# Cross-attention projections reordered: memory keys and values behind the output projection, queries last

### What is the reference?

```python
def hybrid_mixer(h, ...):
    ...
    return y.astype(h.dtype) @ w_out                      # 512x1024 by 1024x1024

def memory_cross_attention(h, mem, mem_norm, w_mq, w_mkv, mq_norm, mk_norm, w_mo):
    mem_h = rms_norm(mem, mem_norm)                       # 256 memory tokens
    q = rms_norm((h @ w_mq).reshape(B, T, MEM_HEADS, MEM_HEAD_DIM), mq_norm)
    k, v = jnp.split(mem_h @ w_mkv, 2, axis=-1)
    k = rms_norm(k.reshape(B, M, MEM_HEADS, MEM_HEAD_DIM), mk_norm)
    ...

for l in range(DEPTH):
    h = rms_norm(x, mix_norm[l])
    x = x + hybrid_mixer(h, ...)
    h = rms_norm(x, xattn_norm[l])
    x = x + memory_cross_attention(h, mem, ...)
    h = rms_norm(x, ffn_norm[l])
    x = x + peer_ffn(h, ...)
```

### What does the change do?

The pairs of the weight stream are numbered in the new order (output, keys, values, queries); their place in the packed weights stays, so that SyncE looks it up. The memory's load and norm move ahead: its two tiles are transposed behind chunks 4 and 5 of the first half of the output projection, in banks 4 to 7. The keys' and values' products follow the output projection without a barrier, and the four transposes of X's tiles stand behind chunks 1, 3, 5 and 7 of the first value group. The queries' products come last. The residual counts its tiles in a new semaphore, residual_added, which frees banks for the keys' products and releases ScalarE's squares one tile at a time. The barriers S_OUT1 and S_NORM2 are gone.

```diff
--- before.py
+++ after.py
...
                     sp.dma_start(gates_dram[t].rearrange("p i c -> p (i c)").rearrange("p (r n) -> p r n", n=2 * P),
                                  zeros.rearrange("p (o n) -> p o n", o=1).to_broadcast([P, NEXP_HI // 2, 2 * P])).then_inc(gates_zeroed, 16)
-                with nc.sync.Fori(MIX_GROUPS // 2, N_PAIRS) as q:
+                for q, at in PACKED_AT.items():
+                    for s in range(2):
+                        sp.wait_ge(w_free[s], l * N_PAIRS + q + 1)
+                        sp.dma_start(wring[:, s].rearrange("p c n -> p (c n)"), w_layer[at, s]).then_inc(w_loaded[s], 16)
+                with nc.sync.Fori(PAIR_MO, N_PAIRS) as q:
                     for s in range(2):
                         sp.wait_ge(w_free[s], l * N_PAIRS + q + 1)
...
                         last = nc.tensor.transpose(PS[:, 2 * (k % 2) + c // 4, (c % 4) * P:(c % 4 + 1) * P],
                                                    hn[:, k % 2, c * P:(c + 1) * P], ident)
                     last.then_inc(transposed, 1)
+
+            def transpose_tile(k, bank0):
+                pe.wait_ge(hn_ready, k + 1)
+                for c in range(DC):
+                    last = nc.tensor.transpose(PS[:, bank0 + c // 4, (c % 4) * P:(c % 4 + 1) * P],
+                                               hn[:, k % 2, c * P:(c + 1) * P], ident)
+                last.then_inc(transposed, 1)
 
             def parts_product(bank_ap, a_hi, a_lo, b_hi, b_lo, first, final):
 
...
                                          w_hi[:, c % WCHUNKS, 0:cols], w_lo[:, c % WCHUNKS, 0:cols], c == 0, c == DC - 1)
                 return product
 
-            def out_projection(q, x0, ring):
+            def out_projection(q, x0, ring, after_chunk=None, second_free=None):
                 for s in range(2):
                     weight_group(DC * (2 * q + s), NT, token_tile(s * NT, (x_hi, x_lo), 512, ring), gemm_done,
-                                 x_chunk=None if s else lambda c: x0 + c + 1)
+                                 free=second_free if s else None, x_chunk=None if s else lambda c: x0 + c + 1,
+                                 after_chunk=None if s else after_chunk)
 
             def row_sums(base, lhsTs, squares):
                 for i, lhsT in enumerate(lhsTs):
...
                 fox_values(NT * FH - 1)
                 fox_output(NT - 1)
                 stage_end(pe, l, S_FOX)
-                out_projection(PAIR_OUT, XP_OUT, ring_out1)
-                stage_end(pe, l, S_OUT1)
-
-                norm_transposes(NT, NT)
-                norm_transposes(2 * NT, MT)
-                stage_end(pe, l, S_NORM2)
+
+                def memory_transposes(c):
+                    if c in (4, 5):
+                        transpose_tile(N_MEM + c - 4, 4 + 2 * (c - 4))
+
+                out_projection(PAIR_OUT, XP_OUT, ring_out1, after_chunk=memory_transposes,
+                               second_free=lambda m: (gained, N_MEM + MT))
+
+                for s in range(2):
+                    weight_group(DC * (2 * PAIR_MK + s), 4, channel_tile(s * 4, (mem_hi, mem_lo), MEM), xg_done,
+                                 free=lambda m: (residual_added, s * 4 + m + 1), x_chunk=lambda c: XP_MEM + c // 2 + 1)
+
+                def query_transposes(c):
+                    if c % 2:
+                        t = c // 2
+                        if t == 0:
+                            pe.wait_ge(xg_stored, 8)
+                        if t >= 2:
+                            pe.wait_ge(gained, N_X + t - 1)
+                        transpose_tile(N_X + t, 4 + 2 * (t % 2))
+
+                for s in range(2):
+                    weight_group(DC * (2 * PAIR_MV + s), MT, token_tile(s * 2, (mem_hi, mem_lo), 512), xg_done,
+                                 free=lambda m: (xg_stored, s * 2 + m + 1), after_chunk=None if s else query_transposes)
                 for s in range(2):
                     weight_group(DC * (2 * PAIR_MQ + s), 4, channel_tile(s * 4, (x_hi, x_lo), SEQ), xg_done,
-                                 x_chunk=None if s else lambda c: XP_MQ + c + 1)
-                for s in range(2):
-                    weight_group(DC * (2 * PAIR_MK + s), 4, channel_tile(s * 4, (mem_hi, mem_lo), MEM), xg_done,
-                                 free=lambda m: (xg_stored, s * 4 + m + 1), x_chunk=lambda c: XP_MEM + c // 2 + 1)
-                for s in range(2):
-                    weight_group(DC * (2 * PAIR_MV + s), MT, token_tile(s * 2, (mem_hi, mem_lo), 512), xg_done,
-                                 free=lambda m: (xg_stored, 8 + s * 2 + m + 1))
+                                 free=lambda m: (gained, N_X + NT) if s else (xg_stored, 8 + m + 1), x_chunk=None if s else lambda c: XP_MQ + c + 1)
                 stage_end(pe, l, S_XPROJ)
                 for i in range(2 * MH):
                     n = SEQ if i < MH else MEM
...
                 fox_out(NT - 1)
                 stage_end(act, l, S_FOX)
                 split_source(x_hi, yT)
+                act.wait_ge(mem_loaded, l * 16 + 16)
+                squares(N_MEM, memx, MT)
+                rstd(N_MEM, MT).then_inc(rstd_ready, MT)
                 split_w(l, PAIR_OUT, 0, LATE, ring=ring_out1)
-                split_w(l, PAIR_OUT, 1, range(DC), ring=ring_out1)
-                split_w(l, PAIR_MQ, 0, EARLY, ring_idle=True)
-                stage_end(act, l, S_OUT1)
-                act.wait_ge(gates_zeroed, 16 * NG)
-                squares(NT, X, NT)
-                act.wait_ge(mem_loaded, l * 16 + 16)
-                squares(2 * NT, memx, MT)
-                rstd(NT, NT + MT).then_inc(rstd_ready, NT + MT)
-                stage_end(act, l, S_NORM2)
-                split_source(x_hi, hT)
+                split_w(l, PAIR_OUT, 1, EARLY, ring=ring_out1)
+                act.wait_ge(gained, N_MEM + MT)
                 for i in range(DC // 2):
                     fn(mem_hi[:, 2 * i:2 * i + 2, :], memT[:, 2 * i:2 * i + 2, :], ACT.Copy).then_inc(x_hi_ready, 1)
-                group_banks = [range(4), range(4, 8), range(8, 12), range(12, 16), range(16, 18), range(18, 20)]
-                for g, banks in enumerate(group_banks):
-                    split_w(l, PAIR_MQ + g // 2, g % 2, LATE)
-                    if g + 1 < len(group_banks):
-                        split_w(l, PAIR_MQ + (g + 1) // 2, (g + 1) % 2, EARLY)
+                split_w(l, PAIR_OUT, 1, LATE, ring=ring_out1)
+                split_w(l, PAIR_MK, 0, EARLY, ring_idle=True)
+                act.wait_ge(gates_zeroed, 16 * NG)
+                for t in range(NT):
+                    act.wait_ge(residual_added, NT + t + 1)
+                    squares(N_X + t, X[:, t:t + 1], 1)
+                    split_w(l, PAIR_MK, 0, LATE[t:t + 1])
+                rstd(N_X, NT).then_inc(rstd_ready, NT)
+                stores = [range(4), range(4, 8), range(8, 10), range(10, 12), range(12, 16), range(16, 20)]
+                for g, banks in enumerate(stores):
+                    if g == 3:
+                        act.wait_ge(gained, N_X + NT)
+                        for c in EARLY:
+                            split_x(x_hi, hT, c)
+                    if g:
+                        split_w(l, PAIR_MK + g // 2, g % 2, LATE)
+                    if g == 3:
+                        for c in LATE:
+                            split_x(x_hi, hT, c)
+                    if g + 1 < len(stores):
+                        split_w(l, PAIR_MK + (g + 1) // 2, (g + 1) % 2, EARLY)
                     for b in banks:
                         act.wait_ge(xg_done, b + 1)
                         if b < 8:
-                            fn(qx[:, b, :], PS[:, b, :], ACT.Copy).then_inc(xg_stored, 1)
-                        elif b < 16:
-                            fn(kx[:, b - 8, :], PS[:, b - 8, 0:MEM], ACT.Copy).then_inc(xg_stored, 1)
+                            fn(kx[:, b, :], PS[:, b, 0:MEM], ACT.Copy).then_inc(xg_stored, 1)
+                        elif b < 12:
+                            fn(vx[:, b % 2, (b - 8) // 2 * 512:((b - 8) // 2 + 1) * 512], PS[:, b - 8, :], ACT.Copy).then_inc(xg_stored, 1)
                         else:
-                            fn(vx[:, b % 2, (b - 16) // 2 * 512:((b - 16) // 2 + 1) * 512], PS[:, b - 16, :], ACT.Copy).then_inc(xg_stored, 1)
+                            fn(qx[:, b - 12, :], PS[:, b - 12, :], ACT.Copy).then_inc(xg_stored, 1)
                 stage_end(act, l, S_XPROJ)
                 split_w(l, PAIR_MO, 0, EARLY, ring=ring_out2, ring_idle=True)
                 act.wait_ge(ss_done, 20 + 2 * MH)
...
         def _(dve):
             v = nc.vector
 
-            def norm(base, src, tiles, gain, dst):
+            def norm(base, src, tiles, gain, dst, bank0=0):
                 def evacuate(t):
                     k = base + t
                     dve.wait_ge(transposed, k + 1)
                     for half in range(2):
```

(40 more changed lines are left out.)

### Where does the old version spend its time?

One profiled execution on the slowest core, in us unless ns is written; L12 is line 12 of the kernel. 1 busy time (PEld: TensorE's weight loads), 2 busy tenths in 40 slices (PEclk: granted clock), 3 DMA queues, 4 the chain that ended last, 5 costly groups with the idle time before them and its releaser, 6 DMA issues.

```text
span 4186.2 us, 56723 instructions
## 1 busy us (share of the span) xinstructions
PE 3915.3 (94%) x18260; PEld 3203.6 (77%) x18260; DVE 2420.0 (58%) x4407; ACT 1553.5 (37%) x2375; POOL 2177.0 (52%) x1722
## 2 busy tenths in 40 slices
PE   7978898999999989999899788989999999899998
PEld 6777667887888878888767766678878888788886
DVE  4456313588942229888654562236989422388886
ACT  3413334333444433333334243343444444333332
POOL 3340252337766647777443403523377676477773
PEclk9988998999999999999999888999999999999999
DMA  3720131144444449999628101211444444599996
GB/s 131 252 80 21 58 114 51 51 161 136 143 151 146 145 165 384 351 356 351 231 102 288 44 21 71 101 51 71 153 133 143 155 144 143 181 381 355 352 353 228
DMA packets 312359, 727.24 MB, mean 174 GB/s; under 512 B 54960, under 2 KB 149264, under 8 KB 306576
## 3 DMA queue, kind: packets, MB, share of 16 engines
q1 hardware_dynamic: 191888, 511.99, 35.7%
q0 software_dynamic: 70464, 139.02, 9.1%
q10 hardware_dynamic: 49856, 74.42, 4.9%
HBM read 605.30 MB, written 119.98 MB: 173 GB/s over the span
## 4 chain that ended last, share of the span: by engine, by line
PE 79%; issue 7%; DVE 5%; POOL 4%; ACT 2%; POOLq 1%; DVEq 1%; DMA 1%; ACTq 0%
PE PS L493 23%; PE PS L494 23%; PE PS L495 23%; POOL w_lo L1922 3%; PE PS L677 1%; PE PS L663 1%; ACT junk L977 1%; PE PS L870 1%; PE PS L681 1%; PE PS L880 1%; DVE hT L1374 1%; PE PS L551 1%; PE PS L487 0%; PE PS L803 0%; POOLq L1927 0%
## 5 line engine op out<-in xcount | busy, mean ns | idle before, releaser
L2011 POOL DMA_INDIRECT gates_dram<-gate_value,gate_place x768 | 850.8, 1108 | 511.5 <-issue 245.4
L1922 POOL TENSOR_TENSOR w_lo<-wring,w_hi 128x512 fp32r<-128x512 f32 (+1 forms) x352 | 452.8, 1293 | 777.2 <-ACT w_hi L1000 773.4
L493 PE MATMUL PS<-h_hi,u_hi 128*128 128x512 f32 x2048 | 798.8, 390 | 10.9 <-DVE u_lo L1728 9.8
L494 PE MATMUL PS<-h_lo,u_hi 128*128 128x512 f32 x2048 | 798.2, 390 | 0.0
L495 PE MATMUL PS<-h_hi,u_lo 128*128 128x512 f32 x2048 | 797.9, 390 | 0.0
L493 PE MATMUL PS<-v_hi,g_hi 128*128 128x512 f32 x1536 | 602.2, 392 | 22.7 <-DVE g_lo L1879 22.7
L1728 DVE TENSOR_TENSOR u_lo<-u_raw,u_hi 128x1024 fp32r<-128x1024 f32 x256 | 312.4, 1223 | 514.7 <-ACT u_hi L1305 506.5
L494 PE MATMUL PS<-v_lo,g_hi 128*128 128x512 f32 x1536 | 601.1, 391 | 0.0
L495 PE MATMUL PS<-v_hi,g_lo 128*128 128x512 f32 x1536 | 600.9, 391 | 0.0
L1305 ACT ACTIVATE u_hi<-u_raw 128x1024 fp32r<-128x1024 f32 x256 | 271.5, 1061 | 751.9 <-PE PS L495 739.4
L1349 ACT ACTIVATE v_hi<-v_raw 128x1024 fp32r<-128x1024 f32 x256 | 271.4, 1060 | 557.9 <-PE PS L495 537.5
(11 more groups left out here) (326 smaller groups left out, 6011.1 us busy)
## 6 DMA issues: line engine op xcount, KB each, us to landing
u_raw<-in_expert_u SPq DMA_DIRECT2D x256, 512.0 KB, 3.6
v_raw<-in_expert_v SPq DMA_DIRECT2D x256, 512.0 KB, 7.4
wring<-in_weights SPq DMA_DIRECT2D x42, 2048.0 KB, 8.1
acts_dram<-act_ring ACTq DMA_DIRECT2D x256, 256.0 KB, 2.0
gates_dram<-zeros SPq DMA_DIRECT2D x6, 8192.0 KB, 54.4
gates<-gates_dram SPq DMA_DIRECT2D x64, 768.0 KB, 8.1
saved<-acts_dram SPq DMA_DIRECT2D x64, 768.0 KB, 13.0
gates_dram<-gate_value,gate_place POOLq DMA_INDIRECT x768
```

Of the source, the lines that this page charges most:

```text
L493: mm(bank_ap, a_hi, b_hi, start=first, stop=False)
L494: mm(bank_ap, a_hi, b_lo, start=False, stop=False)
L1922: g.tensor_tensor(ring[1][:, c % WCHUNKS, 0:cols], wring[:, s, c, 0:cols], ring[0][:, c % WCHUNKS, 0:cols].bitcast(f32), ALU.subtract).the ...
L2011: g.indirect_dma_start(gates_by_place, bass.IndirectOffsetOnAxis(gate_place[:, t, k:k + 1], 0), gate_value[:, t, k:k + 1], None).then_inc( ...
```

### How long did it take before?

| | before |
|---|---|
| time, median of 3 runs | 4187.72 us (4186.95 to 4189.74) |
| the profiled execution's own time | 4188.58 us |
| its span in the trace | 4186.2 us |
| TensorE busy | 3915.3 us, 94% of the span |
| VectorE, ScalarE, GpSimd busy | 58%, 37%, 52% |
| TensorE in the chain that ended last | 79% |
| mean granted clock of TensorE | 0.96 |

### What was predicted before the run?

TensorE was taken to set the pace where the change acts. 25.3 - 5.1 + 1.6 - 0.75 - 2 = 19 us a layer, 38 us in all: 4187.7 - 38 = about 4150 us, range 4141 to 4162.

### What happened to the run time?

The edit saved 0.78% of the run time.

| | before | after |
|---|---|---|
| time, median | 4187.34 us (4186.69 to 4189.74, 4 runs) | 4156.57 us (4152.20 to 4157.63, 4 runs) |
| ratio | | 0.9922, 95% interval 0.9909 to 0.9935 |
| the profiled execution | 4188.58 us, span 4186.2 | 4156.66 us, span 4154.1 |
| TensorE in the chain that ended last | 79% | 81% |

A forecast was written before the change was run, and what follows sets the result against it.

The forecast's parts named there:

- The main cause: Between output projection and next product: the change fills TensorE's 25.3 us gap with key and value products, per layer.
- The transposes: Query norms: 48 remain on the path, between products at the full clock, about 5.1 us instead of 10.2.
- The warm start: Products following the gap: eight at 0.43 us instead of about 0.23 give back 1.6 us a layer.
- The stalls: Second value group: ScalarE's weights wait for query transposes, plus bank waits; 2 us a layer, a guess.
- the closing store: End of the projections, queries last: copies four tiles (2.04 us) where two took 1.29, 0.75 us more.
- The sum: One layer: 25.3 - 5.1 + 1.6 - 0.75 - 2 = 19 us; both layers 38 us.
- nothing outside the stage would change: Whole kernel: only the rebuilt stage's 38 us for two layers was taken off 4187.7, giving about 4150.
- The way to slower: Key products: in-order waits break the stream, clock falls, 23 us doubles; loses 4 us a layer, about 4196; slower 0.03.

### Why was the prediction right in the main and wrong in three terms?

The forecast was 4150 us, 38 us less than before; measured were 4156.57 us, about 31 less, inside the range given.

**The main cause was forecast and is shown.** TensorE's gap between the output projection and the next product is gone. The stage from the output projection to the end of the three projections fell from 167.8 and 169.3 us to 147.2 and 148.1. In the stretch from 480 to 530 us, where TensorE had been busy for 35.05 us at a mean granted clock of 0.83, it was busy for 48.96 at 1.00. Putting only X's squares, root and query transposes back in front of the keys' products cost 8.9 and 6.7 us of the stage and raised the kernel to 4170.96 us, so this overlap is worth about 7.8 of the 20.9 us a layer. Putting only the barrier behind the output projection back (together with a harmless place for the memory's load) left the stage at 147.4 and 147.6 us, and TensorE idle for 0.83 us there instead of 0.26: this barrier as such was worth about half a microsecond. The second barrier that the change removed, behind the norms, was not put back by itself, and the other 13 us a layer were not split by a run. In the chain before the change they stand as the memory's two squares (2.4 us) and its scaling, transposes and gains (4.9 us, from 497.44 to 502.36), the second barrier and the splitting of the queries' first chunk behind it (about 2 us), the squares that waited for the whole residual, and transposes at half the clock.

**The transposes**, which stay on the path, were put at 5.1 us for 48 at the full clock, half of what they had taken; they took 0.87 us for eight, 5.2 in all. **The warm start**, that the products behind the gap no longer begin at the low clock, was put at 1.6 us; its size was not measured by itself, but the keys' products did run at the full clock from the start.

**The stalls and the closing store were put too high.** The sum took off 2 us a layer, a guess, for stalls on the value group's weights and on banks, and 0.75 us because the store that closes the stage copies four tiles instead of two. The trace shows neither: TensorE's idle time inside the new stream is the 0.26 to 0.29 us with which each group of weights starts, and ahead of the first row sum it is 2.07 us both before and after. That is why the stage gave 20.6 and 21.2 us where the sum said 19.

**The step that failed is that nothing outside the stage would change.** The sum counted the rebuilt stage alone. But the change also moved the issue of the memory's load on GpSimd ahead of four low parts of weights (subtractions on GpSimd), to the start of attention, and there the first causal addition on VectorE took 4.84 and 4.71 us in place of 0.79. The 13th causal addition of a layer started 19.7 and 19.5 us after the first, in place of 16.1, so the loss is 3.5 and 3.4 us. Attention as a whole grew from 59.9 and 58.4 us to 64.0 and 61.8, but it varies by itself: in kernels without the long addition it took 58.4 us at a mean granted clock of 0.82 and up to 62.3 at 0.72. Four kernels without the load ahead of the low parts show that it is the load's issue: moved behind them, 0.80 us; issued by SyncE at the same moment, 0.79 us; a memset of 0.95 or 1.22 us in its place, 0.87 and 1.13 us. In all of these the 13th addition started 16.1 to 16.5 us after the first. Three of the four took 4149.4 to 4150.4 us. The stage of the query and key norms, 2.0 us longer, was the rest of what the sum left out. In the changed kernel the stage's 3.8 us above the sum paid for part of the loss, so that the total missed by 6.6 us only: that two errors of opposite sign partly cancelled was luck. That the 6 to 7 us between these kernels and the changed one come from the long addition is told by the rows of the additions (3.5 and 3.4 us); the intervals of the times alone (0.9909 to 0.9935 for the change, 0.9899 to 0.9926 with the load moved behind) overlap, and the kernel with the shorter memset took 4155.20 us although its addition was short, three of its four executions at the low end of the granted clock (0.960 and 0.961). At 0.964, the highest mean clock seen, an execution of it took 4146.49 us, one with the load issued by SyncE 4147.03, and one of the changed kernel 4152.20.

**The way to slower**, that the in-order waits break up the stream and the clock falls, did not happen: the granted clock was 1.00 from 450 us to the end of the stage.

**What stays open.** Why four GpSimd instructions behind the issue of a load keep VectorE out to the end of the last, and otherwise only to the end of the first, no run tells. The stage of the query and key norms took 25.9 us where the granted clock was 0.81 or 0.82 and 27.7 where it was 0.70 or 0.71; why the same instructions met a different clock, no run tells either.

### What carries over to other kernels?

Look in a pipeline for work that does not depend on the result everyone waits for, and put it behind the product that makes the result; a gap of 25 us on the pacing engine was worth 21, and the one barrier of the two in it that was put back by itself about half a microsecond. When an instruction is moved to make this possible, even a load that looks free, read the place it moves to as well: there it stood in front of work that shares something with the engine on the critical path. Issue such a load from a queue whose engine is idle there, or behind the work in question.

### What did the runs show of the hardware that was not expected?

In these traces a VectorE addition whose two inputs lie in SBUF, started while GpSimd subtracts one SBUF tile from another, waits for GpSimd: it took 0.79 us instead of 0.29 when the first of four such subtractions had 0.7 us left, and 1.13 us when it had 1.0 us left. The Trainium skill, "SBUF — State Buffer", section "Who interferes with whom", says that a VectorE instruction with two SBUF inputs contends with a GpSimd instruction that reads SBUF; these rows agree. The Trainium skill, "SBUF — State Buffer", section "Summary: rules for kernel authors", adds that of the two the one that issues second is blocked until the first finishes; the rows at 0.79 and 1.13 us agree. With a load on GpSimd's queue the measurement differs from that rule, and the measurement decides: with a load issued by GpSimd directly ahead, VectorE was blocked until the end of the fourth subtraction (4.84 and 4.71 us, and 4.85 and 4.71 in the kernel that put X's norm back in front of the keys' products), and the four ran in 4.94 us instead of 5.10. The transfer itself, issued by SyncE at the same moment, did not lengthen the addition (0.79 us).

The stage of the query and key norms, where TensorE does little, took 25.9 to 26.7 us or 27.3 to 27.7 us from one layer and execution to the next, with the same instructions: TensorE's row sums took at most 0.61 us each in the short ones and up to 1.06 in the long ones. The length goes with the granted clock of the stage: 0.79 to 0.82 in all the short ones, 0.70 to 0.75 in all the long ones. The two layers of the kernel with the load moved behind the low parts show both (length, busy (instructions) of PE, PEld, DVE, ACT, POOL, then PEclk, DMA share, GB/s):

```profile
583.00:608.89 25.89, 20.18 (x48) 7.17 (x49) 19.34 (x23) 3.21 (x6) 7.61 (x4) 0.81 0.00 0
2646.28:2673.95 27.67, 22.99 (x48) 8.27 (x48) 17.31 (x23) 3.20 (x6) 7.68 (x4) 0.70 0.00 0
```

Attention varies in the same way: 62.2 us at 0.72 and 58.4 at 0.82 in these two layers. Two executions of kernels that differ by a few microseconds cannot be compared by their total alone where such stages lie between; the granted clock of the stages has to be put beside it.
